# Filters, projections, hyena and attention as one stage

## The diff under test

One function, prologue, takes the place of filters, projections, hyena and attention. Each engine has one program in which the steps of the four stand interleaved, with semaphores between them and no meeting before routing. The loads of w_in begin right behind x and the fixed tables. The filters' taps and frequencies stand behind columns 3 to 11; the projections use three banks of PSUM where they had six. The scores of heads 0 and 1 stand around the values, the rest of attention between the steps of hyena. GpSimd takes the sums and differences of the taps and scales the distances; VectorE finds the largest score in the pass that adds the distances; ScalarE copies the turned attention weights and reads x straight from PSUM. Buffers of attention move into ring slots 3 to 5, those of the filters into slots 6 and 7 and the arena, so that only ring slots 0 to 2 are released by the projections' drain, and the experts' loads into all others wait for the end of the stage.

```diff
-def filters(k, x, fixed, dft, filt_tables, filt_w1, filt_w2, filt_w3, zT):
-def projections(k):
-def hyena(k):
-def attention(k, dist, lam_rows):
+TAPS_AT = {3: (0, 1), 4: (2, 3), 5: (4, 5), 6: (6, 7)}
+SUMS_AT = {4: (0, 1), 5: (2, 3), 6: (4, 5), 7: (6, 7)}
+FREQS_AT = {8: (0, 1, 2), 9: (3, 4, 5), 10: (6, 7), 11: (8, 9)}
+def prologue(k, t):
...
+    def load(sync):
+        sync.dma_start(k.x, t["x"].rearrange("b (t p) d -> p (b t) d", p=P)).then_inc(x_loaded, 16)
...
+        for n in range(DK - 2):
+            sync.dma_start(slot(k, n), t["w_in_tiles"][n]).then_inc(k.ready(n), 16)
...
+        sync.wait_ge(taps_put, ST * 4)
+        sync.dma_start(slot(k, DK - 1), t["w_in_tiles"][DK - 1]).then_inc(k.ready(DK - 1), 16)
+        sync.wait_ge(freq_ready, FREQS)
+        sync.dma_start(slot(k, DK - 2), t["w_in_tiles"][DK - 2]).then_inc(k.ready(DK - 2), 16)
...
     def tensor(pe):
+        for c in range(COLUMNS):
+            column(c)
+            if c == 2:
+                pe.wait_ge(sin_done, 1)
+                pe.matmul(k.ps[0:HID, 3, 0:S], b.w2[0:HID, :], b.hid[0:HID, :], start=True, stop=True).then_inc(layer_done, 1)
+            for i in TAPS_AT.get(c, ()):
+                tap(i)
+            for i in SUMS_AT.get(c, ()):
+                tap_sum(i)
+            for i in FREQS_AT.get(c, ()):
+                frequency(i)
+        pe.wait_ge(copied, 8)
+        scores(0)
+        values(0)
+        scores(1)
+        values(1)
         pe.drain().then_inc(k.slot_freed, DK)
+        turn_z(0)
+        pe.wait_ge(copied, 9)
+        turn(0)
+        pe.wait_ge(score_read, 4)
+        pe.wait_ge(z_put, ST)
+        spectrum(0, 0)
+        spectrum(0, 1)
+        pe.wait_ge(copied, 10)
+        outputs(0)
+        turn(1)
...
+        scores(2)
+        mixed_all(0)
+        wave(0, 0)
+        wave(0, 1)
...
+        outputs(1)
+        wave(0, 2)
+        wave(0, 3)
...
@@ vector
+        score(0)
+        combine(0)
+        score(1)
+        combine(1)
+        products(0, 0)
+        products(0, 1)
+        real_part(0)
+        score(2)
+        gate(0, 0)
+        combine(2)
+        for c in range(1, HC):
+            gate(0, c)
+        score(3)
+        combine(3)
+        products(1, 0)
+        products(1, 1)
+        real_part(1)
...
@@ experts, load
-                    if k.use.freed[base + n]:
+                    if Ring.slot_of(base + n) < 3:
                         sync.wait_ge(k.slot_freed, k.use.freed[base + n])
                     else:
                         for name in ("tensor", "scalar", "vector"):
                             sync.wait_ge(k.passed[name], stages_before)
@@ program
-        stages = [first, projections(k), hyena(k), attention(k, t["dist"], t["lam_rows"]), routing(k, n_out)]
+        first_loads, first = prologue(k, t)
+        stages = [first, routing(k, n_out)]
...
-                sync.wait_ge(k.sem("tables_loaded"), 16 * 6)
```

More of the change, by code:

```diff
@@ L262, in misc, with prologue_buffers @@
     return k.arena[:, b + a:b + a + w]
-def filters(k, x, fixed, dft, filt_tables, filt_w1, filt_w2, filt_w3, zT):
+def prologue_buffers(k):
+    b = Core()
+    b.K = area(k, 0, 4096, o=NORD, m=FM)
+    b.Kn = area(k, 4096, 1024, o=NORD)
+    dft_sb = area(k, 5120, 2048)
+    b.dft_sb = dft_sb
+    b.Fwd = view(dft_sb[:, 0:1024], t=ST)
+    b.Inv = view(dft_sb[:, 1024:2048], m=FM)
+    b.u = work(k, 0, 3072, c=12)
+    b.qk = work(k, 3072, 2048, c=8)
+    b.v = work(k, 5120, 1024, t=ST)
+    b.xn = area(k, 0, 2048, t=ST)
+    b.taps = area(k, 0, 4096, t=ST, n=4)
+    b.mag = area(k, 4096, 1024, b=2)
+    b.inv = area(k, 9216, 1024, o=NORD)
+    six, seven = (lambda at, w, n=n: k.ring[:, n * SLOT + at:n * SLOT + at + w] for n in (6, 7))
+    b.z_sb, b.w1, b.w2 = six(0, 256), six(256, 64), six(320, 64)
+    b.arg, b.hid, b.nrev = six(384, 256), six(640, 256), six(896, 256)
+    b.w3, b.decay_sb = seven(0, 2048), seven(2048, 1024)
+    b.decay = view(b.decay_sb, t=ST)
+    b.plus = [work(k, 3072, 1024, t=ST), work(k, 4096, 1024, t=ST)]
+    b.minus = [work(k, 5120, 1024, t=ST), view(six(1152, 1024), t=ST)]
+    b.prods = area(k, 7168, 2048, n=4), work(k, 9216, 2048, n=4)
+    b.Y = work(k, 6144, 2048, m=FM)
+    b.zs = work(k, 8192, 1024, t=ST)
+    b.tmp = area(k, 9216, 1024, c=HC)
+    b.inverse = area(k, 7168, 1024, c=2 * HC)
+    b.hy_m = fix(k, "small")[:, 0:16]
+    three, four, five = (lambda at, w, n=n: k.ring[:, n * SLOT + at:n * SLOT + at + w] for n in (3, 4, 5))
+    b.dist = view(three(0, 512), t=ST)
+    b.lam_sb = three(512, 256)
+    b.bias = view(three(768, 2048), h=HEADS, t=ST)
+    b.s = view(four(0, 2048), b=2, n=4)
+    b.a = view(four(2048, 1024), b=2, t=ST)
+    b.rt = view(four(2048, 1024), n=8)
+    b.aT = view(five(0, 1024), b=2, t=ST)
+    b.oT = view(five(1024, 1024), h=HEADS)
+    b.sq = view(five(2048, 1024), n=2)
+    b.at_m = misc(k, 10, 30)
+    return b
@@ L279, in filters @@
[L279 to L292, removed]
@@ L293, in filters @@
-    minus = [work(k, 0, 1024, t=ST), area(k, 9216, 1024, t=ST)]
-    pairs_put = sem("pairs_put")
-    ones, ones0 = fix(k, "ones"), fix(k, "ones0")
[L296 to L401, removed]
-            dve.wait_ge(freq_put, i)
-            step(dve.tensor_copy(Kn[:, order, :], K[:, order, 0, :]))
-            dve.tensor_tensor(Kn[0:1, order, :], k.ps[0:1, i % 4, :], inv[0:1, order, :], ALU.mult).then_inc(freq_put, 1)
-            step(dve.memset(K[0:1, order, 2, :], 0.0))
@@ new lines, in prologue @@
+    a_put, a_turned, aT_put, o_done, o_put = sem("p_put"), sem("p_turned"), sem("pT_put"), sem("o_done"), sem("o_put")
+    sq_put, ms_done, at_root, at_inverse = sem("sq_put"), sem("ms_done"), sem("at_root"), sem("at_inverse")
+    k.h_splits, k.w_splits, k.w_highs = DK, W_IN_TILES, W_IN_TILES
+    for n in range(DK):
+        k.use.landing(n)
+    ones, ones0 = fix(k, "ones"), fix(k, "ones0")
+    conv_w, conv_b, filt = fix(k, "conv_w"), fix(k, "conv_b"), fix(k, "filt")
+    stat, eps = misc(k, 0, 8), misc(k, 8, 1)
@@ L428, in projections @@
     h_parts = (k.hT_high, k.hT_low)
-    def tensor(pe):
-        for c in range(20):
-            if 6 <= c < 18:
-                pe.wait_ge(convolved, c - 5)
-            elif c >= 18:
-                pe.wait_ge(copied, c - 17)
-            pe.wait_ge(win_split, c + 1)
+    mixT = k.hT
+    z = b.u[:, 8:12, :]
+    m = b.at_m
+    at_rms = m[:, 8:16]
+    scale = DH ** -0.5
+    slopes = [float(np.float32(2.0 ** (-8.0 * (i + 1) / HEADS))) for i in range(HEADS)]
+    SCORE_BANKS = ((3, 4), (5, 2), (6, 7), (6, 7))
@@ new lines, in tensor, with column, values @@
+    def tensor(pe):
+        def column(c):
+            if 3 <= c < 15:
+                pe.wait_ge(convolved, c - 2)
+            elif c >= 15:
+                pe.wait_ge(copied, c - 14)
+            pe.wait_ge(win_split, c + 1)
+            for i, kk in enumerate(KK_ORDER):
+                if c == 0:
+                    pe.wait_ge(hT_split, i + 1)
+                for n, (wp, hp) in enumerate(PASSES):
+                    last = pe.matmul(k.ps[:, c % 3, 0:S], w_parts(c)[wp][:, kk, :], h_parts[hp][:, kk, :],
+                                     start=(i == 0 and n == 0), stop=(i == DK - 1 and n == 2))
+            last.then_inc(column_done, 1)
+        def values(i):
+            pe.wait_ge(win_split, W_IN_TILES)
@@ L443, in tensor @@
             last.then_inc(column_done, 1)
-        pe.wait_ge(win_split, W_IN_TILES)
-        for t in range(ST):
-            for kk in range(DK):
-                for n, (i, j) in enumerate(PASSES):
-                    last = pe.matmul(k.ps[:, 6 + t, :], h_parts[i][:, kk, t * P:(t + 1) * P], v_parts[j][:, :, kk, :],
-                                     start=(kk == 0 and n == 0), stop=(kk == DK - 1 and n == 2))
-            last.then_inc(column_done, 1)
-        pe.drain().then_inc(k.slot_freed, DK)
@@ L453, in raw, with tap @@
-    def raw(c):
-        return slot(k, c // 3)[:, (c % 3) * D:(c % 3 + 1) * D].rearrange("p (k f) -> p k f", k=DK)
+        def tap(i):
+            ti, n = i // 4, i % 4
+            if i == 0:
+                pe.wait_ge(taps_loaded, 32)
+                pe.wait_ge(sin_done, 2)
+            if i >= 3:
+                pe.wait_ge(taps_put, i - 2)
+            pe.matmul(filter_bank(i), b.hid[0:HID, ti * P:(ti + 1) * P], b.w3[0:HID, n * HY:(n + 1) * HY],
+                      start=True, stop=True).then_inc(taps_ready, 1)
@@ new lines, in tap_sum, with frequency @@
+        def tap_sum(i):
+            ti, n = i // 4, i % 4
+            direction, order = n // 2, n % 2
+            pe.wait_ge(abs_done, i + 1)
+            pe.matmul(k.ps[:, 6 + order, :], ones0 if direction and ti == 0 else ones, b.mag[:, i % 2, :],
+                      start=(ti == 0 and direction == 0), stop=(ti == ST - 1 and direction == 1)).then_inc(l1_done, 1)
+        def frequency(i):
+            order, mm = i // (FM + 1), i % (FM + 1)
+            if i == 0:
+                pe.wait_ge(dft_loaded, 16)
```

(308 more changed lines are left out.)

368 lines of the change are left out of this document (91 added, 277 removed).

## The program it belongs to

```python
def first_block(x, ...):
    hn = _rmsnorm(x, attn_norm_g[l])
    proj = jnp.einsum('bsd,dn->bsn', hn, w_in[l])              # 1024 -> 3072 columns
    hy = _hyena_mixer(proj[..., :HYENA_COLS], ...)             # columns 0 to 1535
    q, k, v = jnp.split(proj[..., HYENA_COLS:], 3, axis=-1)
    at = _diff_attention(q, k, v, lam, lam_init, subln_g[l])   # 4 heads, two score maps each
    x = x + jnp.einsum('bsm,md->bsd', jnp.concatenate([hy, at], axis=-1), w_out[l])
    x = x + _expert_choice_ffn(_rmsnorm(x, ffn_norm_g[l]), w_router[l], w_gate[l], w_up[l], w_down[l])

def _hyena_mixer(proj, ...):
    u = conv_b + short convolution of proj over 3 tokens
    x1, x2, v = jnp.split(u, 3, axis=-1)
    k_freq = jnp.fft.rfft(_hyena_filters(...), axis=0)         # depends on weights alone
    for n, gate in enumerate((x1, x2)):
        z = gate * (_fft_conv(z, k_freq[:, n], L) + skip[n] * z)
    return _rmsnorm(z in 8 groups)
```

## Baseline

| | |
|---|---|
| median of 3 runs | 2730.09 us (2724.57 to 2733.65) |
| profiled execution, its own time | 2725.3 us |
| its span in the profile | 2723.1 us |
| TensorE busy | 2213.3 us (81%) |
| VectorE busy | 924.5 us (34%) |
| ScalarE busy | 658.4 us (24%) |
| GpSimd busy | 219.4 us (8%) |
| read from memory | 751.88 MB, 276 GB/s over the span |

### One profiled run, no edit

One profiled execution on the slowest core, in us unless ns is written; L12 is line 12 of the kernel. 1 busy time (PEld: TensorE's weight loads), 2 busy tenths in 40 slices (PEclk: granted clock), 3 DMA queues, 4 the chain that ended last, 5 costly groups with the idle time before them and its releaser, 6 DMA issues.

```text
span 2723.1 us, 33428 instructions
## 1 busy us (share of the span) xinstructions
PE 2213.3 (81%) x13558; PEld 1322.1 (49%) x13558; DVE 924.5 (34%) x1536; ACT 658.4 (24%) x1157; POOL 219.4 (8%) x220
## 2 busy tenths in 40 slices
PE   6977766667776667776666789999999899899998
PEld 2954312222212222212222268876788688776886
DVE  5634200000000000000000069766565566664554
ACT  1412100000000000000000045521554555544554
POOL 0010000000000000000000059333000000040000
PEclk9987856665556665556666589999999899899999
DMA  6042599999999999999999955531554354332540
GB/s 240 1 174 110 234 425 425 426 425 425 426 425 425 425 425 426 425 425 425 426 425 425 425 212 191 191 124 60 237 191 179 148 185 174 143 132 108 191 176 16
DMA packets 80432, 753.94 MB, mean 277 GB/s; under 512 B 9863, under 2 KB 10024, under 8 KB 16936
## 3 DMA queue, kind: packets, MB, share of 16 engines
q1 hardware_dynamic: 77200, 747.96, 67.1%
q10 hardware_dynamic: 3160, 5.00, 0.6%
HBM read 751.88 MB, written 1.05 MB: 276 GB/s over the span
## 4 chain that ended last, share of the span: by engine, by line
PE 51%; DMA 39%; DVE 6%; ACT 1%; issue 1%; POOL 1%; DVEq 0%; POOLq 0%; ACTq 0%; SPq 0%
DMA ring<-in_w_up 20%; DMA ring<-in_w_gate 19%; PE ps L1287 12%; PE ps L1300 9%; PE ps L1289 6%; PE ps L1000 3%; PE ps L441 2%; PE ps L791 2%; PE ps L1024 2%; PE ps L1583 2%; PE ps L1795 2%; PE ps L1954 1%; PE ps L1232 1%; PE ps L1610 1%; PE ps L1009 1%
## 5 line engine op out<-in xcount | busy, mean ns | idle before, releaser
L1000 PE MATMUL ps<-ring,arena 128*32 128x352 f32 x3072 | 471.1, 763 | 175.8 <-DMA ring<-in_w_gate 92.2
L1287 PE MATMUL ps<-hsplit,w 128*128 128x512 f32 x1408 | 500.4, 398 | 0.0
L1289 PE MATMUL ps<-hsplit,w 128*128 128x256 f32 x1408 | 394.9, 280 | 0.0
L1000 PEld LDWEIGHTS ps<-ring,arena 128*32 128x32 f32 x3072 | 112.2, 154 | 525.3 <-DMA ring<-in_w_gate 188.5
L1287 PEld LDWEIGHTS ps<-hsplit,w 128*128 128x128 f32 x1408 | 264.5, 188 | 64.4
L1053 DVE TENSOR_TENSOR arena<-arena,ps 128x352 f32<-128x352 f32 x32 | 15.2, 518 | 825.1 <-ACT arena L1042 825.1
L1042 ACT ACTIVATE arena<-ps 128x352 f32<-128x352 f32 x32 | 13.1, 460 | 1158.1 <-PE ps L1000 1158.1
L1289 PEld LDWEIGHTS ps<-hsplit,w 128*128 128x128 f32 x1408 | 265.8, 189 | 3.1
L1300 PE MATMUL ps<-w,hidsplit 128*128 128x512 f32 x1056 | 255.4, 391 | 0.0
L1365 DVE TENSOR_TENSOR w<-ring,w 128x1024 fp32r<-128x1024 f32 x176 | 227.8, 1298 | 28.6 <-ACT w L1323 28.4
L1300 PEld LDWEIGHTS ps<-w,hidsplit 128*128 128x128 f32 x1056 | 192.1, 188 | 40.8
(11 more groups left out here) (394 smaller groups left out, 2484.8 us busy)
## 6 DMA issues: line engine op xcount, KB each, us to landing
ring<-in_w_gate SPq DMA_DIRECT2D x96, 1408.0 KB, 35.1
ring<-in_w_up SPq DMA_DIRECT2D x96, 1408.0 KB, 35.9
ring<-in_ffn_w SPq DMA_DIRECT2D x88, 1536.0 KB, 6.4
work<-in_w_down SPq DMA_DIRECT2D x64, 1536.0 KB, 37.2
ring<-in_w_down SPq DMA_DIRECT2D x32, 1536.0 KB, 35.9
work<-in_w_up SPq DMA_DIRECT2D x32, 1408.0 KB, 32.9
work<-in_w_gate SPq DMA_DIRECT2D x32, 1408.0 KB, 33.0
ring<-in_w_down SPq DMA_DIRECT2D x32, 1024.0 KB, 35.1
```

Source lines behind the costliest of these rows:

```text
L1000: last = pe.matmul(k.ps[32 * g:32 * g + CAP, 2 * w + half, 0:FH], xe[:, kk, :], slot(k, base + n)[:, g * FG + half * FH:g * FG + (half + 1 ...
L1287: pe.matmul(k.ps[:, bank(c, w), :], k.w13[:, b, w, 0, kk, :], k.hsplit[:, :, kk, :], start=(kk == 0), stop=False, skip_group_check=True)
L1289: last = pe.matmul(k.ps[:, bank(c, w), 0:S], k.w13[:, b, w, 1, kk, :], k.hsplit[:, 0, kk, :], start=False, stop=(kk == DK - 1), skip_group ...
```

## Forecast, written ahead of the run

The start was taken as stages whose engines wait for one another, with experts behind waiting for weights. Ending the mixers at 202 instead of 237 us gives 35 us, plus about 1 for a warmer clock: 2694 us, range 2680 to 2712.

## Measured

The kernel now needs 1.6% less time.

The changed kernel took 2684.98 us (median of 4 runs, 2678.74 to 2685.69) against 2727.77 us before (now the median of 4): a ratio of 0.9836, 95% interval 0.9812 to 0.9859, 43 us. Measured again beside the last experiments it took 2679.28 us against 2729.50: 0.9811, interval 0.9798 to 0.9825, 50 us. The first profiled execution took 2685.08 us, its span is 2683.2 us.

What follows compares the result with a forecast made beforehand.

Steps and rivals of the forecast that it cites:

- the second half: Hyena and attention: interleaved they would take 68 us instead of 92 and end near 202 us.
- the first half: Filters, columns and values: with filter matmuls fitted between the columns, values done near 134 us, 11 us sooner.
- the output projection: The stage after the mixers: a warmer clock there would save about 1 us more.
- waiting for the second sine: In the filters and columns: some 6 us of waiting, added to the matmul estimate.
- Routing: Stage before the experts: keeps its 70 us and hides about 30 us of expert weight loads that now start with it.
- the start's gain leaves the end: Start of the kernel, before the experts: whatever time it loses should also leave the kernel's end; 35 us summed there.
- The way to slower: In the start's stages: in-order queues block one another, nothing overlaps, and late slots add their cost: 2747 us; slower 0.03.
- The 17 us put on slots loaded late: Expert weight loads: in the slower case, five late ring slots would cost 17 us.

## Review

### Why the prediction was right in kind and low in size

The main cause of the gain, 43 us and 50 in a second measurement, is that attention now runs inside hyena's waits (hyena alone took 52.0 us before, with TensorE busy for 37.1). With attention put behind hyena again, and nothing else undone, the kernel took 2717.1 us instead of 2685.0: 32 of the 43 us (38 of 50 against the second measurement). These kernels were not measured together; of two that were, both with all filter work ahead of the columns, the one with the mixers interleaved took 2685.6 us and the one with attention behind hyena 2725.5, 40 us. Putting the filters between the columns is worth 7.0 us, measured side by side (2686.2 against 2679.3 us). With both undone, the 2725.5 us are 4 below the kernel before (2729.3 beside it): that is all that the meetings, the earlier loads and the lighter work of VectorE give together without interleaving. The parts, 40, 7 and 4, make 51 where the second measurement has 50; with the overlap at 32, as the first measurement has it, they make 43.

The forecast was 36 us less, 2694 us, in a range from 2680 to 2712. The first measurement lies inside it, the second (2679.3 us) 0.7 us below. The sum came out nearer than its largest term: the second half was 13 us better than forecast, while the first half and routing fell 2 to 3 us short and the output projection 1.

*The first half, forecast to end at 134 us instead of 145.* It ended at 136.4 us, and at 134.7 in a second profile. Right. The estimate was 113 us of matmuls on TensorE (34 for the filters, 75 for the projections, 4 for two heads' scores) and 6 us of waiting for the second sine. TensorE was busy for 112.7 us. The wait is in the chain of waits of the changed kernel (L606 is the sine, L419 the first tap behind it) and leaves TensorE idle for 3.8 us. So is one that the forecast had not priced, the two reciprocals (L720) in front of the frequencies, with 2.3 us of idle time:

```profile
34.05 0.42 ACT ring L606
34.47 0.14 issue
34.61 3.75 PE ps L419 x4
...
70.08 3.28 DVE arena L720
73.35 0.02 issue
73.38 3.37 DVE arena L720
```

The gain is small beside the 55 us that the filters had stood alone, because TensorE was busy for 42.7 of them, and that work had to go somewhere: in the changed first half it is busy for 112.7 of 122.4 us.

*The second half, forecast at 68 us instead of 92.* It took 54.6 us. This is the step that was mis-sized, by 13 us. The forecast took hyena's chain, 52 us, and TensorE's work for both mixers, 60 us, and put waits on top. But 26.2 us of that work had been read from a stage in which TensorE's granted clock (a share of full speed) stood at 0.50, while the row that the forecast showed for it, 0.67 from 190 to 210 us, also held hyena's end, at 0.93 to 1.00; interleaved with hyena it stood at 0.94, and the same work is shorter. The lines of attention's output product, in the kernel before and after (line, engine, names, shapes, count, then busy us and mean ns):

```profile
L682 PE MATMUL ps<-arena,work 128*128 128x256 f32 x16 | 8.3, 673 | 4.1 <-DVE arena L763 4.1
```

```profile
L488 PE MATMUL ps<-ring,work 128*128 128x256 f32 x16 | 4.2, 384 | 0.8 <-ACT ring L622 0.8
```

A matmul takes 384 ns where it took 673. The sum of the work was therefore near 46 us, not 60, and the end came within 2 us of hyena's own: 54.6 us against 52.7 for hyena alone when attention is put behind it. The clock made room but is the smaller part of the gain: attention behind hyena took 36 us at a clock of 0.64, and 37 us with idle matmuls that lifted the clock to 0.87, 9 of them the idle matmuls' own. Some 28 us of attention alone would be left at that clock, an estimate, and the overlap hides nearly all of it. The page "TensorE: Matmul & The Clock Gate" of the Trainium skill, Part 1, says that the default state is throttled and that activity releases the throttle; the traces agree, with 0.50 over the 40 us in which attention stood alone and 0.94 where it is mixed with hyena.

*Routing, forecast to keep its 70 us and to hide the loads that now start with it.* It took 73.1 us in one profile and 69.8 in another. The loads were hidden: nothing moved in the last 14 us before the experts. Of the 3 us of the first profile, 2.7 are the router's product, 6.7 us where it was 4.0, at a granted clock of 0.50 where it was 0.89; in the second profile it took 3.8 us, so this is not the change. The 1 us expected from a warmer clock in the output projection did not come (29.51 against 29.49 us): its first 3.5 us ran at 0.50 in both kernels, and in the 4.4 us before them, hyena's end, TensorE was busy for 2.0 us. Where idle matmuls ran behind each step of attention, the output projection began at 1.00 and took 27.72 us.

*That the start's gain leaves the end.* Right: from the experts' first product to the end it took 2412 to 2419 us in all eight profiles. A spread of 7 us is left in which single executions differ behind that point.

*The way to slower, in-order queues blocking one another until nothing overlaps.* It did not happen, and its price was too high: with nothing overlapped the kernel took 2725.5 us, not 2747. The 17 us put on slots loaded late were not there: in that run, too, nothing was loaded in the last 18 us before the experts.

### What to carry to other kernels

Two independent chains in which no engine is full were worth interleaving here, and the longer chain alone was the better forecast than the sum of the work plus waits: 54.6 us together, where the longer one took 52 to 53 alone and the shorter one 36 to 40 (two heads' scores, some 2 us of TensorE's time, had moved ahead). Before adding up TensorE's work from a stage, look at the granted clock of that stage; work read at 0.50 shrank here when other work filled the gaps. A stage in which one engine is already busy for four fifths of the time gave little when it was spread out: 7 us of 55. And a difference of 7 us in 2700 is settled by two kernels measured together, not by medians from different times and chips.

### What the runs showed of the hardware that was not expected

The router's product in routing took 6.7 us at a granted clock of 0.50 in the first profile of the changed kernel and 4.0 us at 0.89 before, with the same transposes at 0.61 and 0.60 in front of it (us, then as above; the changed kernel first):

```profile
227.80:234.50 6.70, 6.64 (x33) 6.54 (x31) 0.94 (x4) 0.00 (x0) 0.00 (x0) 0.50 0.95 402
```

```profile
274.30:278.30 4.00, 3.95 (x32) 3.85 (x31) 0.92 (x4) 0.00 (x0) 0.00 (x0) 0.89 1.00 428
```

Nothing in its own instructions differs, and it is not the change: the second profile of the same changed kernel has it short (start us, us, what, in the two chains of waits, the first profile first).

```profile
227.80 6.66 PE ps L943 x32
```

```profile
226.05 3.80 PE ps L943 x32
```

Over the eight profiles it stood at 0.50 and took 6.6 to 6.7 us in five, and at 0.89 to 0.94 and 3.7 to 4.0 us in three: the kernel before, the changed kernel's second profile and one of the two with filters ahead of the columns. So one kernel shows both, and some 3 us of the difference between two executions come from here. Why the clock comes back in some of them was not tried.

The changed kernel itself gave medians 5.7 us apart in two measurements (2685.0 and 2679.3) beside nearly the same time of the kernel before (2727.8 and 2729.5); the second profile is 5.1 us sooner at the experts' first product (259.1 against 264.1 us), 2 us of it in the first half and 3 in routing.
